# Splitting the first weight column after x's first token group, one panel for gated values and gates, and constant products on TensorE before x has landed

## The edit

At the start, eight 128 by 128 products of the constants (and one before each later x group) are put ahead of the transposes; their results are overwritten. The split of the first half-panel moves from before the last x group to behind the first one. The first output chunk is computed in two halves of 256 tokens, the second as before. The transposes of parameters, and what uses them, move one panel later. In the GLA stage a head's 256 value columns and 256 gate columns are loaded side by side as 512 columns, and one product gives both for a tile of 128 tokens. ScalarE copies values and gates out of PSUM tile by tile and applies Silu once per head over all four tiles.

```diff
-        add("gla_v", "odd_w_in", 0, [D + GV * hd], TM)
-        add("gla_g", "odd_w_in", 0, [2 * D + GV * hd], TM)
+        add("gla_vg", "odd_w_in", 0, [D + GV * hd], RMA)
+        add("gla_vg", "odd_w_in", 512, [D + GV * hd], RMB)
...
+                if stage == "gla_vg":
+                    dst = raw_row(n).rearrange("p (k n) -> p k n", n=512)
+                    for i in range(2):
+                        src = w[name][row:row + 512, col + i * D:col + i * D + GV].rearrange("(k p) n -> p k n", p=P)
+                        sp.dma_start(dst[:, :, i * GV:(i + 1) * GV], src).then_inc(raw_loaded[s], 16)
+                    return
...
+            def warm(count):
+
+                for n in range(count):
+                    pe.matmul(psum[n % GEMM_BANKS][:, 0:P], ident[:, :], ones[:, :], start=True, stop=True)
+
+            warm(8)
             for t in range(TT):
+                if t:
+                    warm(1)
                 pe.wait_ge(x_loaded[t], 16)
...
+            def first_panel():
+
+                w_ready(1)
+                dst = next_chunk()
+                for half in range(2):
+                    tok = slice(half * PANEL, half * PANEL + PANEL)
+                    for k in range(KC):
+                        if k % 4 == 0:
+                            for t in (2 * half, 2 * half + 1):
+                                aux_read(pe, "x", t, k // 4)
+                        ins = product3(dst[:, tok], w_hi[:, 0, k, :], w_lo[:, 0, k, :], x_hi[:, k, tok],
+                                       x_lo[:, k, tok], k == 0, k == KC - 1)
+                ins.then_inc(chunk_done, 1)
...
-            gemm("conv_in", x_hi, x_lo, panels=1, ready=x_turned)
+            first_panel()
+            gemm("conv_in", x_hi, x_lo, panels=1)
             pe.wait_ge(S["par_loaded"], 16 * len(PARAMS))
...
             def value_gate_products(hd, upto):
 
+                n = FIRST_PANEL["gla_vg"] + 2 * hd
                 while hd < GH and at["gate"] < upto:
...
+                    pair, j, t2, kk = at["gate"] // 16, at["gate"] // 4 % 4, at["gate"] // 2 % 2, at["gate"] % 2
+                    t, k = 2 * pair + t2, 2 * j + kk
+                    if at["gate"] % 4 == 0:
+                        w_ready(2 * n + j + 1)
+                    if k == 0:
+                        vg_rows[t] = next_chunk()
+                    tok, cols = slice(t * P, (t + 1) * P), slice(512 * kk, 512 * kk + 512)
+                    ins = product3(vg_rows[t][:, :], x_hi[:, k, tok], x_lo[:, k, tok], piece(w_hi, 2 * n + j)[:, cols],
+                                   piece(w_lo, 2 * n + j)[:, cols], k == 0, k == KC - 1)
+                    if k == KC - 1:
                         ins.then_inc(chunk_done, 1)
+                    elif t == TT - 1 and kk == 1:
+                        ins.then_inc(pieces_used, 1)
...
# ScalarE (VectorE makes the matching lo parts in the same order)
             for t in range(TT):
+                if t == 1:
+                    split_chunk()
                 for i in range(2):
-                    if t == TT - 1 and i == 0:
-                        split_chunk()
                     bank = wait_aux(act, ("x", t, i))
...
+            def token_rows(hd, t):
...
+                act.activation(GVV[:, hd % 2, t, :], bank[:, 0:GV], ACT.Copy)
+                free_chunk(act.activation(GG[:, hd % 2, t, :], bank[:, GV:2 * GV], ACT.Copy), c)
+
+            def gate_silu(hd):
+
+                chunk_read(act, stage_chunk("gla_vg") + 4 * hd + TT - 1)
+                act.activation(GG[:, hd % 2, :, :], GG[:, hd % 2, :, :], ACT.Silu).then_inc(S["silu_ready"], 1)
```

## The program it belongs to

```python
def even_mixer(x, w_in, conv_w, conv_b, ...):
    proj = x @ w_in
    conv_val, conv_gate, z, xbc, dt = jnp.split(proj, [c0, c1, c2, c3], axis=-1)
    u = conv_val * jax.nn.sigmoid(conv_gate)
    u = causal_depthwise_conv(u, conv_w, conv_b)
    ...

def odd_mixer(x, w_in, w_gate2, b_gate, head_norm_g, w_out):
    proj = x @ w_in
    q, k, v, g_out, g_low = jnp.split(proj, [s0, s1, s2, s3], axis=-1)
    log_g = jax.nn.log_sigmoid((g_low @ w_gate2 + b_gate).astype(jnp.float32)) / GLA_TAU
    o = gla_chunked(q, k, v, log_g)            # 4 heads, 256 value columns each
    o = rms_norm(o, head_norm_g).reshape(bsz, seqlen, GLA_DV_TOTAL) * jax.nn.silu(g_out)
    return o @ w_out
```

## Baseline

| what | value |
|---|---|
| median time of 3 runs | 2232.47 us (2231.71 to 2234.24) |
| span of the profiled execution | 2232.6 us, mean granted clock 0.996 |
| TensorE matmuls busy | 2191.7 us, 98% of the span |
| TensorE weight loads busy | 1815.8 us, 81% |
| VectorE, ScalarE busy | 1398.9 us (63%), 1035.7 us (46%) |
| chain that ended last | PE 88%, DVE 6%, ACT 4%, issue 1%, DMA 1% |
| TensorE idle before the first large product | 2.62 us, until a lo part of x |
| granted clock, 12 to 14 us; 15.5 to 18.5 us; 19.5 to 22 us | 1.00; 0.50; 1.00 |

### Profiler output for the unedited kernel

One profiled execution on the slowest core, in us unless ns is written; L12 is line 12 of the kernel. 1 busy time (PEld: TensorE's weight loads), 2 busy tenths in 40 slices (PEclk: granted clock), 3 DMA queues, 4 the chain that ended last, 5 costly groups with the idle time before them and its releaser, 6 DMA issues.

```text
span 2232.6 us, 28015 instructions
## 1 busy us (share of the span) xinstructions
PE 2191.7 (98%) x11085; PEld 1815.8 (81%) x11085; DVE 1398.9 (63%) x2068; ACT 1035.7 (46%) x1826; POOL 131.4 (6%) x142
## 2 busy tenths in 40 slices
PE   8999999999999999999999999999999999999998
PEld 6886888888888888888888788888877787888777
DVE  5999877675756565735477575656553834641664
ACT  3253765353646542345435354553353534523453
POOL 1020000130000000400013000000000000000000
PEclk9999999999999999999999999999999999999999
DMA  6352235423676553321151446754233132132113
GB/s 176 103 153 86 76 100 181 163 67 132 187 219 156 158 158 99 120 76 57 57 194 62 151 102 203 189 132 118 90 132 95 38 95 78 56 95 94 57 40 122
DMA packets 188360, 260.54 MB, mean 117 GB/s; under 512 B 18083, under 2 KB 140710, under 8 KB 184006
## 3 DMA queue, kind: packets, MB, share of 16 engines
q1 hardware_dynamic: 172854, 198.52, 27.9%
q0 software_dynamic: 5712, 37.90, 7.3%
q10 hardware_dynamic: 9664, 22.33, 2.7%
HBM read 222.17 MB, written 9.18 MB: 104 GB/s over the span
## 4 chain that ended last, share of the span: by engine, by line
PE 88%; DVE 6%; ACT 4%; issue 1%; DMA 1%; ACTq 0%; DVEq 0%
PE gemm L852 25%; PE gemm L854 25%; PE gemm L853 25%; PE aux L983 3%; PE aux L854 2%; PE aux L853 2%; PE aux L852 2%; DVE w_lo L2673 1%; PE aux L1671 1%; ACT w_hi L1741 1%; PE gemm L1159 1%; DVE x_lo L2696 1%; DVE work L2811 1%; PE aux L1657 1%; PE aux L1626 1%
## 5 line engine op out<-in xcount | busy, mean ns | idle before, releaser
L852 PE MATMUL gemm<-x_hi,w_hi 128*128 128x512 f32 x1296 | 517.3, 399 | 5.2 <-DVE x_lo L2696 5.1
L853 PE MATMUL gemm<-x_lo,w_hi 128*128 128x512 f32 x1296 | 506.8, 391 | 0.0
L854 PE MATMUL gemm<-x_hi,w_lo 128*128 128x512 f32 x1296 | 506.7, 391 | 0.0
L2673 DVE TENSOR_TENSOR w_lo<-raw,w_hi 128x1024 fp32r<-128x1024 f32 x222 | 278.6, 1273 | 267.6 <-ACT w_hi L1741 266.6
L1741 ACT ACTIVATE w_hi<-raw 128x1024 fp32r<-128x1024 f32 x222 | 229.1, 1053 | 219.1 <-PE gemm L854 172.2
L852 PEld LDWEIGHTS gemm<-x_hi,w_hi 128*128 128x128 f32 x1296 | 244.6, 189 | 74.0 <-issue 17.1
L854 PEld LDWEIGHTS gemm<-x_hi,w_lo 128*128 128x128 f32 x1296 | 244.5, 189 | 51.9
L853 PEld LDWEIGHTS gemm<-x_lo,w_hi 128*128 128x128 f32 x1296 | 244.9, 189 | 47.4
L2669 DVE TENSOR_TENSOR w_lo<-raw,w_hi 128x1024 fp32r<-128x1024 f32 x140 | 169.2, 1221 | 171.4 <-ACT w_hi L1739 162.3
L852 PE MATMUL gemm<-w_hi,y_hi 128*128 128x512 f32 (+1 forms) x640 | 245.3, 383 | 1.1 <-DVE h L2760 1.1
L853 PE MATMUL gemm<-w_lo,y_hi 128*128 128x512 f32 (+1 forms) x640 | 242.2, 378 | 0.0
(11 more groups left out here) (418 smaller groups left out, 3312.5 us busy)
## 6 DMA issues: line engine op xcount, KB each, us to landing
raw<-in_mlp_w_dram SPq DMA_DIRECT2D x52, 1024.0 KB, 5.7
raw<-in_w_in_dram SPq DMA_DIRECT2D x31, 1024.0 KB, 5.3
work<-in_mlp_w_dram SPq DMA_DIRECT2D x18, 1024.0 KB, 11.9
work<-work POOLq DMA_DIRECT2D x12, 1024.0 KB, 7.0
raw<-in_odd_w_in_dram SPq DMA_DIRECT2D x12, 1024.0 KB, 5.3
raw<-in_even_w_in_dram SPq DMA_DIRECT2D x10, 1024.0 KB, 5.2
raw<-in_even_w_in_dram SPq DMA_DIRECT2D x16, 512.0 KB, 5.3
raw<-in_xa_w_k_dram SPq DMA_DIRECT2D x8, 1024.0 KB, 5.2
```

What stands on the lines that cost most here:

```text
L852: pe.matmul(dst, a_hi, b_hi, start=first, stop=False)
L853: pe.matmul(dst, a_hi, b_lo, start=False, stop=False)
L854: return pe.matmul(dst, a_lo, b_hi, start=False, stop=last)
L2673: dve.tensor_tensor(w_lo[:, s % W_SLOTS, :, :], raw_panel(s // 2)[:, :, half], w_hi[:, s % W_SLOTS, :, :].bitcast(F32), ALU.subtract)\
```

## Measured

The edit hardly moved the run time (+0.48%).

The changed kernel takes 2243.98 us (median of 4 runs, 2241.43 to 2244.42) against 2233.35 us before: a ratio of 1.0048, 95% interval 1.0034 to 1.0062. It is slower, by some 10.6 us.

A forecast was written before the change was run, and what follows sets the result against it. TensorE, 98% busy, was taken to bound both the start and the GLA stage. From 2232.5 us, 4.5 us for the wide products and 0.9 us for the start were subtracted, giving 2227.1 us, range 2224.0 to 2231.0.

The forecast's parts named there:

- the next pieces are asked for late enough: GLA stage: the fourth weight piece is needed over 10 us after its slot is freed; a split takes 1.05 + 1.22 us.
- ScalarE's extra copies find an engine about half idle: GLA stage: ScalarE, about half idle, has room for the added copies; no time was charged for them.
- The wide products' term: GLA stage: 384 products of 512 columns replace 768 of 256, saving 0.0117 us each, 4.5 us, all on the path.
- The start: Kernel start: net gain 0.9 us, from 0.4 us earlier start and 0.8 us for clock, less 0.3 us for narrow halves.
- The even odds that the constant products prevent the half clock: Kernel start: even chance that constant products avoid some 1.6 us lost in eight half-clock products, counted as 0.8 us.
- The named way to the other side: TensorE waits 2.3 us per split at four heads and the output hand-over, 11.5 us, ending about 2238 us; slower given 0.07.

## Looking back

### Why the prediction was wrong

- **The main cause.** The change is slower because at the end of each GLA head VectorE's queue holds a lo split of the next weights ahead of the last gated tile and the gate bias. That split waits 5.16 us for its hi part, which ScalarE makes after four copies, a table load (1.28 us) and a Silu (1.06 us). TensorE, in order, waits 3.64, 3.64 and 5.09 us for what stands behind it, and the half clock after the three waits costs about 5.5 us more in all. With VectorE's split moved behind them the ratio to before fell from 1.0048 to 1.0006; with VectorE's order kept and ScalarE's hi part made before the table load and the Silu (2.34 us) each wait shrank by 2.4 us and the ratio was 1.0001.
- **The step that failed:** "the next pieces are asked for late enough", by which the wide products' gain was to be all on the path. The prediction compared when a slot comes free with when TensorE needs the piece, and that much held: no wait for a weight piece shows in the changed kernel's stage. It did not ask what stands behind the split on the engines that make it. The Trainium skill's page "TensorE: Matmul & The Clock Gate" (section "Architectural detail: the array is 16× 32×32, not 1× 128×128") says that ScalarE's and VectorE's queues are strictly first in, first out. The trace agrees: the gated tile that the Silu does not touch, whose other inputs were there by about 1018 us, started at 1024.39 us.
- **"ScalarE's extra copies find an engine about half idle"** failed in the same way. ScalarE is 46% busy, but its work from the last tile's square at 1017.20 us to the hi part's end at 1022.68 us is one unbroken sequence, and it is that sequence that VectorE waits for.
- **The wide products' term was about right:** 4.5 us predicted; 1.23 us measured for one head's 192 narrow products in a row, 4.9 us if all four heads give as much. With VectorE's split moved the stage without its waits (151.1 - 4.85 us) is 3.7 us shorter than the one before without its wait (150.6 - 0.6 us). It never reached the total: those 4.85 us of other waits took its place.
- **The start was mis-sized and mis-read.** The prediction gave 0.9 us, of which 0.4 us by an earlier start. The first large product came 3.25 us earlier (12.25 against 15.50 us): the first weights had landed by 8.28 us, when their hi split began, and the banks of the last group were freed sooner than assumed. What it did not see is the new wait of 1.5 to 3.6 us at the last parameter transpose, again a wait behind another engine's queue, with half clock after those of 2.1 us and more. With the changes at the start alone the ratio to before was 0.9999 [0.9990, 1.0008]: no net gain is shown, and the 0.9 us is not excluded.
- **The even odds that the constant products prevent the half clock:** without them (and with VectorE's split moved) the first products ran at full clock as well (granted clock 1.00 from 12 to 20 us), and the time did not differ beyond the noise. The earlier start, by the weight split and the two halves, is enough.
- **The named way to the other side** (TensorE waits for weight splits because one head holds all four slots, 2238 us) had the sign, not the mechanism. Later splits of the same pieces made the kernel faster, and their own waits were 1.1 us at two heads.

What stays open: with VectorE's split moved the median of ten runs is 2235.34 us, 5 us above the one that was profiled. The profiled one has no half clock from 1280 to 1320 us (granted clock 1.00), where the profiled execution of the kernel before has 0.91. The other nine, which left no trace, have a mean clock of 0.995 or 0.996 against its 0.999; where they lose it isn't known. It is no gain of the change: the kernel before has three executions of 31 at 0.999 too, and they took 2229.26 to 2229.82 us, against 2230.16 us here. A kernel with both orders mended was not tried.

### What to carry to other kernels

When work is moved to another place in a helper engine's program, ask what stands behind it in that queue and who waits for that, not only when the work's own result is needed: three splits cost TensorE 12.4 us of waits because the gated tile and the gate bias stood behind them, while the result of such a split was first asked for 4.0 us after the transposes that it held up (1028.29 against 1024.27 us, with the split moved). An engine's busy share says nothing of this; read its sequence in the stretch where another engine waits. Price a wait of TensorE with the half clock that may follow, which here added almost half as much again.

### What the runs showed of the hardware

- The half clock did not follow the length of the wait alone: after 3.64 us the granted clock was 0.50 (1026 to 1030 us), after 2.71 us at the same transposes of a later head, with ScalarE's hi part earlier, it stayed at 1.00, and after 2.1 us at the start, with VectorE's split moved, it averaged 0.81 over 38 to 46 us.
- A table load cost what its row says and nothing more: it began at 1019.38 us and the Silu at 1020.68 us, 1.30 us later. The Trainium skill's page "ScalarE: Activation LUTs" (section "What ACT_TABLE_LOAD costs") gives about 1.28 us for the load, which agrees, and about 1.38 us more for a drain at each change of set, which these rows do not show.
